# S5's preparation moved into the first FFN, its states and outputs between the projections, gelu, GLU and y's norm inside the attention steps

## The edit

S5's preparation (kk, its Toeplitz tile, the transposed state weights) runs in 16 pieces between the FFN1 tiles of the second and third part, its inputs loaded in FFN1, and its results are kept for all four groups. The tiles of u are projected second to fifth; u and y are turned by a store to a scratch in HBM and a fetch in place of transposes. States, scans and outputs of the four groups lie between projections 5 and 11, with outputs by 16 matmuls a group in place of 24. Rotary and index scores come later in the projections. The attention steps carry gelu of two tiles, GLU, the sum of squares and y's norm. w_out begins with its four y tiles of the first three columns before the last attention block is turned.

```diff
+TANH_AT = {10 + 2 * n: n for n in range(ST)}
+GATE_AT = {11 + 2 * n: n for n in range(ST)}
+SQUARE_AT = {12 + 2 * n: n for n in range(ST)}
+SUM_AT = {13 + 2 * n: n for n in range(ST)}
+ROOT_AT, BCAST_AT = 20, 21
+SSM_AT = {24: (0, 1), 25: (2, 3)}
+SSM_HI_AT = {25: (0, 1), 26: (2, 3)}
+SSM_LO_AT = {26: (0, 1), 27: (2, 3)}
+OUT_SPLIT_AT = {10: 16, 12: 17, 15: 18, 17: 19}
+PREP = {}
+for m in range(4):
+    for i in range(4):
+        PREP[4 * m + i + 1] = (m, i)
+DVE_STEPS, POOL_STEPS = 291, 86
 SMALL = 72
...
+        S5P = ExitStack()
...
+        ca = sb("ca", [P, 4, 2, GI, L + 1, GC], at=S5P)
+        wst = sb("wst", [P, 4, 2, GI, P], at=S5P)
+        toep = sb("toep", [P, 4, 2 * GI, P], at=S5P)
...
+            def load_s5(layer):
+
+                sp.wait_ge(*h_done.at(layer, KT - 1))
...
+                sp.dma_start(d_raw, a["ssm_d"][ds(layer, 1)].rearrange("o g c -> c (o g)"), allow_slow_non_contiguous=True).then_inc(s5w_in.sem, 16)
+
+            def u_store(layer, m):
+
+                sp.wait_ge(*z_copy.at(layer, T_U[m]))
+                sp.dma_start(scratch[0, m], u_t[:, m].rearrange("p s j -> p (s j)")).then_inc(u_out[m].sem, 16)
+
+            def u_fetch(layer, m):
+
+                if m >= 2:
+                    sp.wait_ge(*y_out[m - 2].at(layer, 15))
+                sp.wait_ge(*u_out[m].at(layer, 15))
+                v = scratch[0, m].rearrange("(g c) (s j) -> c s g j", c=GC, s=L)
+                for s in range(L):
+                    sp.dma_start(u8[s * GC:(s + 1) * GC, m % 2], v[:, s]).then_inc(u_in[m].sem, 16)
+
+            def y_store(layer, m):
+
+                sp.wait_ge(*y_copy.at(layer, m))
+                sp.dma_start(scratch[1, m], u8[:, m % 2].rearrange("p g j -> p (g j)")).then_inc(y_out[m].sem, 16)
+
+            def y_fetch(layer, m):
+
+                sp.wait_ge(*y_out[m].at(layer, 15))
+                v = scratch[1, m].rearrange("(t c) (g j) -> c g t j", c=GC, g=2 * GI)
+                for g in range(2 * GI):
+                    sp.dma_start(u_t[g * GC:(g + 1) * GC, m], v[:, g]).then_inc(y_in[m].sem, 16)
...
+                            if ffn == 0 and f == 4:
+                                load_s5(l)
...
+                            if m == 9:
+                                u_store(l, 0)
+                                u_store(l, 1)
+                                u_fetch(l, 0)
+                                u_fetch(l, 1)
+                            if m == 10:
+                                u_store(l, 2)
+                                u_store(l, 3)
+                            if m in (14, 15):
+                                y_store(l, m - 14)
+                                u_fetch(l, m - 12)
+                                y_fetch(l, m - 14)
+                            if m in (17, 18):
+                                y_store(l, m - 15)
+                                y_fetch(l, m - 15)
...
+            def s5_prepare(l, slot):
+
+                if slot - 1 in PREP and PREP[slot - 1][1] == 1:
+                    s5_toeplitz(l, PREP[slot - 1][0])
+                if slot in PREP:
+                    m, i = PREP[slot]
+                    act.wait_ge(*prep_mm.at(l, 4 * m + i))
+                    if i < 2:
+                        act.wait_ge(*toep0.at(l, m))
+                        nc.scalar.activation(toep[0:GC, m, i * GI:(i + 1) * GI, :].rearrange("c g n -> c (g n)"), ps[0:GC, 6, :],
+                                             ACT.Copy).then_inc(prep_copy.sem, 1)
+                    else:
+                        nc.scalar.activation(wst[:, m, i - 2].rearrange("p i n -> p (i n)"), ps[:, 6, :],
+                                             ACT.Copy).then_inc(prep_copy.sem, 1)
+
+            def s5_toeplitz(l, m):
+
+                act.wait_ge(*kk_d.at(l, m))
+                for s in range(1, L):
+                    act.dma_start(toep[s * GC:(s + 1) * GC, m, :, s * GC:P], toep[0:GC, m, :, 0:P - s * GC]).then_inc(toep_in[m].sem, 16)
...
+                        if ffn == 0:
+                            s5_prepare(l, prep_slot(p, f - FIRST_TILE[p]))
...
+                for m in range(2):
+                    act.wait_ge(*y_in[m].at(l, 16 * 2 * GI - 1))
+                    gelu(m)
+                for e in range(NA):
+                    b, h = e // HEADS, e % HEADS
+                    p_exps(e)
+                    if e in GELU_AT:
+                        act.wait_ge(*y_in[GELU_AT[e]].at(l, 16 * 2 * GI - 1))
+                        gelu(GELU_AT[e])
+                    if e in TANH_AT:
+                        n = TANH_AT[e]
+                        used(act, l, m0 + 12 + n)
+                        if n >= 2:
+                            act.wait_ge(*ssm_y.at(l, n - 2))
+                        nc.scalar.activation(glu_t[:, n % 2, :], ps[:, 4 + n % 2, :], ACT.Tanh, scale=0.5,
+                                             bias=half_bias[:, n:n + 1]).then_inc(glu_act.sem, 1)
+                    if e in SQUARE_AT:
+                        n = SQUARE_AT[e]
+                        act.wait_ge(*ssm_y.at(l, n))
+                        if n >= 2:
+                            act.wait_ge(*ssm_ss.at(l, n - 2))
+                        nc.scalar.activation(sq_t[:, n % 2, :], ssm_t[:, n, :], ACT.Square).then_inc(ssm_sq.sem, 1)
+                    for n in SSM_HI_AT.get(e, ()):
+                        act.wait_ge(*ssm_f.at(l, n))
+                        nc.scalar.activation(h_hi[:, AT + n, :].rearrange("p (j t) -> p j t", t=L),
+                                             ssm_t[:, n, :].rearrange("p (t j) -> p j t", t=L), ACT.Copy).then_inc(ssm_hi.sem, 1)
+                    p_copy(e)
+                    if e in OUT_SPLIT_AT:
+                        split_hi(l, m0 + OUT_SPLIT_AT[e])
...
+                    half = (slice(0, NS), slice(NS, P))
+                    step(*(V.tensor_tensor(hs[half[g], 0, :, g, 1:J + 1], X[0][half[g]], M[0][half[g]], ALU.subtract) for g in range(2)),
+                         V.tensor_tensor(hs[half[0], 1, :, 0, 1:J + 1], X[1][half[0]], M[1][half[0]], ALU.add))
+                    V.tensor_tensor(hs[half[1], 1, :, 1, 1:J + 1], X[1][half[1]], M[1][half[1]], ALU.add).then_inc(hs_done.sem, 1)
                     dve.wait_ge(*hs_done.at(l, m))
...
+                        mask0()
                     if t == 4:
-                        rope(2)
...
+                        step(V.memset(hs[:], 0.0), V.memset(dec[:, :, :, 0:1], 0.0))
+                    if t in STATES_AT:
+                        s5_scan(STATES_AT[t])
+                    if t >= 9:
+                        if t == 9:
...
+                for e in range(NA):
+                    b, h = e // HEADS, e % HEADS
+                    mask_head(e)
+                    if b:
+                        att_step(b - 1, h)
+                    if b > 1 and h == 0:
+                        att_step(b - 2, 8)
                     if b < QB - 1:
+                        topk_round(b + 1)
+                        topk_round(b + 1)
+                    if e in S5_LO_AT:
+                        s5_lo(S5_LO_AT[e])
+                    if e in GATE_AT:
+                        n = GATE_AT[e]
+                        dve.wait_ge(*glu_act.at(l, n))
+                        V.scalar_tensor_tensor(out=ssm_t[:, n, :], in0=glu_t[:, n % 2, :], scalar=1.0,
+                                               in1=u_t[:, n].rearrange("p a b -> p (a b)"), op0=ALU.add, op1=ALU.mult).then_inc(ssm_y.sem, 1)
+                    if e - 1 in OUT_SPLIT_AT:
+                        split_lo(l, m0 + OUT_SPLIT_AT[e - 1])
+                    if e == ROOT_AT:
+                        dve.wait_ge(*ssm_ss.at(l, ST - 1))
+                        rms(l, 2, 4 * SW, step)
+                    for n in SSM_AT.get(e, ()):
+                        if n == 0:
+                            dve.wait_ge(*bcast.at(l, 2))
+                        V.scalar_tensor_tensor(out=ssm_t[:, n, :], in0=ssm_t[:, n, :], scalar=half_gain[:, n:n + 1],
+                                               in1=ps[:, 6, :], op0=ALU.mult, op1=ALU.mult).then_inc(ssm_f.sem, 1)
+                    for n in SSM_LO_AT.get(e, ()):
+                        dve.wait_ge(*ssm_hi.at(l, n))
+                        V.tensor_tensor(h_lo[:, AT + n, :].rearrange("p (j t) -> p j t", t=L),
+                                        ssm_t[:, n, :].rearrange("p (t j) -> p j t", t=L),
+                                        h_hi[:, AT + n, :].bitcast(F32).rearrange("p (j t) -> p j t", t=L), ALU.subtract).then_inc(mix_done.sem, 1)
+                    if h == 7 and b < QB - 1:
                         topk_end(b + 1)
+                norm_scale(l, 2, step)
+                norm_column(l, 2)
...
+                pool.wait_ge(*ct_done.at(l, 2))
+                pool.wait_ge(*bb_done.at(l, 0))
+                settle(pool)
+                for m in range(3):
+                    Q.memset(toep[:, m], 0.0).then_inc(toep0.sem, 1)
```

(237 more changed lines are left out.)

436 lines of the change are left out of this document (122 added, 314 removed).

## What the kernel has to compute

```python
proj = h @ w_in
q, k, v, qi, ki, wi, u = jnp.split(proj, IN_SPLITS, axis=-1)
q, k, qi, ki = rope(...)                       # partial rotary
attn = dsa_attention(q, k, v, qi, ki, wi)      # index scores, top 128 keys, softmax over them, 8 heads
y = s5_ssm(u, a_re, a_im, log_dt, b_re, b_im, c_re, c_im, d_skip)   # h_t = A h_(t-1) + B u_t; y_t = Re(C h_t) + D u_t
y = jax.nn.gelu(y)
y = y * jax.nn.sigmoid(y @ glu_w + glu_b)
mixed = jnp.concatenate([rms_norm(attn, attn_gain), rms_norm(y, ssm_gain)], axis=-1)
return mixed @ w_out
```

## Where the time went without the edit

| | |
|---|---|
| median of 3 runs | 2311.95 us (2311.73 to 2312.78) |
| profiled execution, its own time | 2313.54 us |
| its span | 2311.8 us |
| TensorE busy | 2176.8 us (94%) |
| VectorE busy | 1315.3 us (57%) |
| ScalarE busy | 710.4 us (31%) |
| GpSimd busy | 258.7 us (11%) |
| chain that ended last | PE 85%, DVE 7%, ACT 3% |
| mean granted TensorE clock | 0.905 |

### One profiled run, no edit

How to read it: one execution, slowest core, us unless ns; L and a number is a source line. 1 busy time by engine, 2 the same in 40 slices (tenths; PEclk the granted TensorE clock), 3 DMA queues, 4 the chain that set the end, 5 groups by cost and what they waited for, 6 DMA issues and landing times.

```text
span 2311.8 us, 25949 instructions
## 1 busy us (share of the span) xinstructions
PE 2176.8 (94%) x9780; PEld 1735.9 (75%) x9780; DVE 1315.3 (57%) x2079; ACT 710.4 (31%) x1098; POOL 258.7 (11%) x471
## 2 busy tenths in 40 slices
PE   4899999997898999999999999999789989999998
PEld 3788888765666788888888888886566678888887
DVE  6777664665563565553467674565656346536334
ACT  3332223322223342222343222242222344222223
POOL 3000000093420000000000000005453000000000
PEclk7999999995566999999999999999755689999999
DMA  7556563411000254533346574532100013544332
GB/s 246 155 164 209 173 210 91 88 52 33 6 6 13 70 169 132 182 111 99 91 129 199 155 230 153 148 86 68 47 6 6 6 46 124 177 146 144 102 95 79
DMA packets 375509, 256.94 MB, mean 111 GB/s; under 512 B 38000, under 2 KB 353112, under 8 KB 375384
## 3 DMA queue, kind: packets, MB, share of 16 engines
q1 hardware_dynamic: 366048, 251.49, 36.2%
q10 hardware_dynamic: 9336, 3.79, 0.8%
HBM read 250.78 MB, written 2.10 MB: 109 GB/s over the span
## 4 chain that ended last, share of the span: by engine, by line
PE 85%; DVE 7%; ACT 3%; issue 2%; ACTq 2%; SPq 1%; DMA 0%; POOL 0%; DVEq 0%
PE ps L1577 24%; PE ps L1579 23%; PE ps L1578 23%; PE ps L1872 3%; PE ps L1823 2%; PE ps L1870 2%; ACTq L794 2%; PE ps L1779 1%; PE ps L1798 1%; PE ps L1789 1%; PE ps L1771 1%; DVE score L1271 1%; DMA sel<-in_consts 0%; PE ps L1601 0%; PE ps L1860 0%
## 5 line engine op out<-in xcount | busy, mean ns | idle before, releaser
L1577 PE MATMUL ps<-h_hi,w_hi 128*128 128x512 f32 x1728 | 687.0, 398 | 21.2 <-DVE h_lo L1357 10.4
L1579 PE MATMUL ps<-h_hi,w_lo 128*128 128x512 f32 x1728 | 678.9, 393 | 0.0
L1578 PE MATMUL ps<-h_lo,w_hi 128*128 128x512 f32 x1728 | 678.7, 393 | 0.0
L922 DVE TENSOR_TENSOR w_lo<-stage,w_hi 128x1024 fp32r<-128x1024 f32 (+2 forms) x320 | 376.5, 1200 | 76.1 <-ACT w_hi L596 72.4
L1577 PEld LDWEIGHTS ps<-h_hi,w_hi 128*128 128x128 f32 x1728 | 328.3, 190 | 98.8 <-issue 20.6
L596 ACT ACTIVATE w_hi<-stage 128x1024 fp32r<-128x1024 f32 (+2 forms) x322 | 318.7, 1017 | 222.5 <-PE ps L1579 221.9
L1579 PEld LDWEIGHTS ps<-h_hi,w_lo 128*128 128x128 f32 x1728 | 327.6, 190 | 69.5
L1578 PEld LDWEIGHTS ps<-h_lo,w_hi 128*128 128x128 f32 x1728 | 328.4, 190 | 67.2 <-issue 1.4
L1577 PE MATMUL ps<-g_hi,w_hi 128*128 128x512 f32 x704 | 274.4, 390 | 0.0
L1579 PE MATMUL ps<-g_hi,w_lo 128*128 128x512 f32 x704 | 274.1, 389 | 0.0
L1578 PE MATMUL ps<-g_lo,w_hi 128*128 128x512 f32 x704 | 274.0, 389 | 0.0
(11 more groups left out here) (301 smaller groups left out, 2117.9 us busy)
## 6 DMA issues: line engine op xcount, KB each, us to landing
stage<-in_ffn_w SPq DMA_DIRECT2D x210, 512.0 KB, 4.5
mod_stage<-in_mod_w SPq DMA_DIRECT2D x144, 512.0 KB, 5.5
stage<-in_ffn_w SPq DMA_DIRECT2D x64, 448.0 KB, 4.0
stage<-in_w_in SPq DMA_DIRECT2D x20, 512.0 KB, 3.8
mod_first<-in_mod_w SPq DMA_DIRECT2D x16, 512.0 KB, 9.4
stage<-in_w_out SPq DMA_DIRECT2D x16, 512.0 KB, 3.8
x_in<-in_x SPq DMA_DIRECT2D x4, 512.0 KB, 5.1
stage<-in_w_in SPq DMA_DIRECT2D x8, 256.0 KB, 3.5
```

Of the source, the lines that this page charges most:

```text
L922: V.tensor_tensor(w_lo[:, c % RING, 0:n], stage[:, c % RING, 0:n], w_hi[:, c % RING, 0:n].bitcast(F32), ALU.subtract).then_inc(w_split_lo. ...
L1577: mm(out, hi, rhs_hi, start=first, stop=False)
L1578: mm(out, hi, rhs_lo, start=False, stop=False)
L1579: return mm(out, lo, rhs_hi, start=False, stop=last)
```

## Forecast, written ahead of the run

TensorE sets the end, at full clock in projections and mostly half in attention. Per layer 62 + 26 + 5 - 3 gives 90 us, less 20 in FFN1 and 20 in projections: 50, 100 in two. Predicted 2,208 us, range 2,165 to 2,255.

## On the chip

Run time went down by 5.0%.

The changed kernel takes 2194.61 us (2192.65 to 2200.16) against 2312.31 us: a ratio of 0.9495, 95% interval 0.9477 to 0.9513, or 117.7 us less. The forecast was 2,208 us.

A forecast was written before the change was run, and what follows sets the result against it.

The forecast's parts named there:

- main mechanism: Attention steps: taking S5 out removes its matmuls, copies and waits from half-clock TensorE; loop about 150 us, 62 saved a layer.
- four terms of the sum: Per layer: 62 us saved in attention steps, 28 behind them; 20 paid in FFN1, 20 in the projections.
- FFN1's: FFN1: kk matmuls of 3.24 us for each of four groups, with transposes and seams, cost 20 us a layer.
- The bare steps: Attention steps without S5: 2.7 to 4.2 us each by VectorE's top-k in earlier blocks, some 4.7 by TensorE in the last.
- what GLU adds to them: Attention steps: up to 2.7 us of half-clock TensorE in eight steps, plus 5 to 8 us for function tables around gelu.
- Behind the steps: After the attention loop: gelu, GLU and norm gone saves 26 us a layer, stutter 5, half clock gives back 3.
- the stutter of w_out: Start of w_out, which stutters for about 6 us: the change saves 5 us a layer there.
- half clock: First w_out tiles after the attention loop run at half clock and give back 3 us a layer.
- The projections: Projections receive states, y and VectorE scans of about 6 us, less their old S5 pieces: 20 us a layer paid.
- the strongest way to the other side: u/y store and fetch and VectorE stall every projection, table loads stretch the loop to 200 us: 2,325 us; slower had chance 0.05.

## Review

### Why the prediction was right in its time, and where its terms were off

The time was forecast at 2,208 us (2,165 to 2,255) and measured at 2194.61, with 117.7 us gained where 104 were expected. (The terms of the forecast add up to 100 us; the other 4 have no term.) The main mechanism was the one forecast. All four terms of the sum were off in size, and one of them, FFN1's, because a mechanism was missing.

**The main cause: S5's matmuls left the attention steps, where TensorE runs at about half clock and sets the pace.** The prediction said that these matmuls are on the path and put the steps at about 150 us after 211.7. They took 135.1 and 132.3 us. In the old steps TensorE idled only 30.0 of the 211.7 us. That its busy time was the matter, and not the waits of the S5 chain, was shown by the old kernel with only the products of the states with C left out: its steps fell to 164.9 and 170.4 us and the whole kernel by 82.9 us, while TensorE still waited for S5's states and copies for 26.8 us in layer 0, after 25.2. With S5 moved but gelu, GLU and the norm put back behind the steps, the steps took 124.5 us, 87.2 less than before, of which 80.4 are busy time of TensorE and 6.7 idle time; the kernel gained 73.6 of the 117.7 us. The state products cost 35.6 us of busy TensorE a layer in the old steps and 8.0 us among the projections, where the clock is at 0.99 and a product covers both halves of the partitions. The other S5 matmuls (the kernel matrix kk of a chunk, transposes, states) were not taken out by themselves.

**The bare steps were priced well; what GLU adds to them was not.** The prediction counted 2.7 to 4.2 us for steps set by top-k (a range over the widths of a block; the mean of 559 ns that it cites does not give it) and 4.7 us for those of the last block. With GLU behind the steps the logits of the four blocks follow each other by some 2.7, 3.6, 4.3 and 4.65 us. To these it added up to 2.7 us for GLU in eight steps, at most 21.6, and 5 to 8 us for function tables, so up to 27 to 30 us above the bare steps. This term is mis-sized: gelu, GLU and the norm lengthen the steps by 10.6 us in layer 0 and 7.4 in layer 1. Waits took up little of the work: TensorE's idle time in the steps fell by 4.2 us in layer 0 and 0.7 in layer 1, and its busy time rose by 14.8 and 8.1. What the forecast did not have is that the mean granted clock rose with the work, from 0.50 to 0.58 and from 0.51 to 0.62, and the attention products took less time with it (the logits 41.5 us after 45.1). Why it rose was not tried, so this part of the gain is luck. The tables were loaded five times in layer 0's steps at 1283 ns each, around gelu; Tanh needed no load. The Trainium skill, page ScalarE: Activation LUTs, section Table sets: the hidden batching unit, lists exp and tanh in one set; the trace agrees, with no load at any of the four Tanh.

**Behind the steps** the prediction counted 28 us a layer (26 for gelu, GLU and the norm, 5 for the stutter of w_out, less 3 for half clock). Measured: 22.9 and 26.3. The early y halves of w_out fill a wait for the last attention block (5.4 us of idle time when they are left in order), but are paid for in part where w_out ends: there TensorE idles 2.4 us, and in layer 0 the clock falls to its lower level for some 10 us. With w_out begun in order the kernel took 2199.29 us, a difference of 4.7 us that the intervals do not resolve. What makes the end of w_out wait was not tried.

**FFN1 was to pay 20 us and paid 30.** TensorE's pieces were sized right: with GpSimd's products of C and B with the powers of A set to zero, the second and third part took 250.1 us against 229.9 before, 20.2 us for the pieces. What the prediction had left out is that these products, now run beside FFN1, slow VectorE: its weight splits went from 1172 to 1572 ns, TensorE waited 6.0 us for them, and the second part was 9.7 us longer than without the products. The kernel without them took 2176.21 us, 18.4 less. The Trainium skill, GPSIMD Engine Reference, section Specifications, states that GpSimd shares its SBUF interfaces with VectorE and contends with instructions of two SBUF inputs; the trace agrees, since the update of x with one input from PSUM stayed at 750 ns.

**The projections** were to pay 20 us and paid 13.0 and 11.6. The forecast counted stalls from scans, rotary and index scores; TensorE idled 5.8 us of 113.9 there, after 6.5 of 100.9. The outputs took 3.5 us a group, more than the 2.6 forecast, and no wait for the store and fetch of u and y shows in the stretch: the strongest way to the other side, in which these stall every projection, did not come.

The steps came out 15 to 18 us a layer better than their term and the projections 7 to 8; FFN1 came out 10 us worse and the stretch behind the steps 2 to 5. That these errors partly cancel, so that the sum ended closer to the time than its terms, is luck.

### What to carry to other kernels

In a loop where TensorE sets the pace at a low clock, work moved out of it into a dense stretch can cost less there than it gave back. Here the steps lost 80.4 us of busy TensorE a layer with S5, and it came back as 20.2 us in FFN1 and 13.7 more busy in the projections. Part of that is the clock (one group's kk took 6.13 us in the steps and 3.84 between FFN1's tiles, with the same instructions) and part is fewer instructions (the state products). Work added to such a loop can cost less than behind it, here 10.6 us in the steps for 31.6 behind them, but in this case few of these us were filled waits, and the clock's share cannot be planned from these runs. When work of GpSimd moves beside a stretch in which VectorE feeds TensorE, look at the mean time of VectorE's two-input instructions before counting the move as free.

### What was not expected of the hardware

- GpSimd's two-input products lengthened VectorE's instructions with two SBUF inputs: 1283 to 1995 ns, 1172 to 1572 and 692 to 1321 in the mean of a stretch in which GpSimd was busy for 85.0 of 141.9 us.
- The mean granted clock of the attention steps did not follow how much TensorE had to do. Without the state products the old steps fell from 181.7 busy of 211.7 us to 130.4 of 164.9, and the clock rose from 0.59 to 0.66. With gelu, GLU and the norm taken out of the new steps they fell from 116.0 busy of 135.1 us to 101.2 of 124.5, and the clock fell from 0.58 to 0.50.
